# A two-layer encoder trunk: pooling groups by falling width, second tile's sums later, copies dealt out

### What is the reference?

```python
POOL_WINDOWS = (2, 4, 8, 16)

def pool_mixer(h, w_in, w_group, scale, w_out):
    u, z = jnp.split(h @ w_in, 2, axis=-1)
    ...   # means[g]: trailing mean of group g of u (256 channels) over POOL_WINDOWS[g] frames
    pooled = (jnp.stack(means, axis=2) - uf).astype(h.dtype)
    mixed = jnp.einsum('bsgc,gcd->bsgd', pooled, w_group).reshape(B, S, D_MODEL) * scale
    return (mixed * jax.nn.silu(z)) @ w_out

def reference(x, p, ...):
    for i in range(DEPTH):
        if i < N_A:
            h = rms_norm(x, a_norm[i])
            x = x + pool_mixer(h, a_w_in[i], a_w_group[i], a_scale[i], a_w_out[i])
        else:
            ...   # k, v from rms_norm(x, kv_norm) @ w_kv; q, z from rms_norm(x, b_norm[j]) @ b_w_in[j]
            o = stick_breaking_attention(q, k_sh, v_sh)
            ...
            x = x + (o * jax.nn.silu(z)) @ b_w_out[j]
        x = x + (p[i] @ ple_w[i]) * jax.nn.sigmoid(x @ ple_gate_w[i])
    return x
```

### Which lines change?

The pooling groups of layer 0 are permuted to the widths 16, 8, 4, 2; the weights and scales are permuted with them on the host. In the first tile, the squares and sums of the second tile move from groups 0 to 2 into groups 2 and 3. In both gated adds the copies of a tile's x to bf16 for tiles 2 and 3 are no longer eight in a row one tile ahead, but one behind each sigmoid of the tile before. VectorE's normed blocks of the last tile (`dve_xh1(e, 3, c)`) go in pairs ahead of takes 4 to 7, not all ahead of take 3. The first logits of the attention wait for 14 takes, not 16; the first cumulative matmul waits for all 16.

```diff
-POOL_W = (2, 4, 8, 16)
+GROUPS = (3, 2, 1, 0)
+POOL_W = (16, 8, 4, 2)
...
@@ pe_program
-                if g < 2 and tt + 1 < NTT:
-                    pe_rms(e, tt + 1, 4 * g, 7)
-                    pe_rms(e, tt + 1, 4 * g + 1, 7)
+                h = g - 2 if tt == 0 else g
+                if 0 <= h < 2 and tt + 1 < NTT:
+                    pe_rms(e, tt + 1, 4 * h, 7)
+                    pe_rms(e, tt + 1, 4 * h + 1, 7)
                 pe_group(e, tt, g)
...
-        e.wait_ge(v_f, 16)
+        e.wait_ge(v_f, 14)
         pe_qk(e, 0, 0)
@@ pe_tri
         if n >= 1:
             e.wait_ge(a_g, n)
+        else:
+            e.wait_ge(v_f, 16)
@@ act_program
-                if more and g < 3:
-                    for c in ((0, 1), (2, 3, 4, 5), (6, 7))[g]:
+
+                for c in ((), (), (0, 1), (2, 3, 4, 5, 6, 7))[g] if tt == 0 else ((0, 1), (2, 3, 4, 5), (6, 7), ())[g]:
+                    if more:
                         act_sq(e, tt + 1, c)
-                if more and g == 2:
+                if more and g == (3 if tt == 0 else 2):
                     act_rstd(e, tt + 1, 7)
-        act_copy(e, 0, 0)
-        act_copy(e, 0, 1)
+        for tt in (0, 1):
+            for c in range(NC_):
+                act_copy(e, 0, tt, c)
         for tt in range(NTT):
             for n in range(NC_):
                 if tt >= 1:
                     act_sq(e, NTT + tt - 1, n)
                 act_sg(e, 0, tt, n)
+
+                if 1 <= tt < NTT - 1:
+                    act_copy(e, 0, tt + 1, n)
             if tt >= 1:
                 act_rstd(e, NTT + tt - 1, 7)
-            if tt + 2 < NTT:
-                act_copy(e, 0, tt + 2)
...
         for tt in range(NTT):
             for n in range(NC_):
                 act_sg(e, 1, tt, n)
-            if tt + 2 < NTT:
-                act_copy(e, 1, tt + 2)
+                if 1 <= tt < NTT - 1:
+                    act_copy(e, 1, tt + 1, n)
@@ dve_program
         for t in range(16):
-            if t == 3:
-                for c in range(NC_):
-                    dve_xh1(e, 3, c)
+            if 4 <= t < 8:
+                dve_xh1(e, 3, 2 * t - 8)
+                dve_xh1(e, 3, 2 * t - 7)
@@ prep_inputs
-        "a_w_in": f(a_w_in[0]),
+        "a_w_in": f(f(a_w_in[0]).reshape(D, 2, 4, 256)[:, :, GROUPS, :].reshape(D, 2 * D)),
...
```

More of the change, by code:

```diff
@@ L372, in pe_program @@
                     pe_out0(e, tt - 1, OUT0[g][0])
-                if g < 2 and tt + 1 < NTT:
-                    pe_rms(e, tt + 1, 4 * g + 2, 7)
-                    pe_rms(e, tt + 1, 4 * g + 3, 7)
+                if 0 <= h < 2 and tt + 1 < NTT:
+                    pe_rms(e, tt + 1, 4 * h + 2, 7)
+                    pe_rms(e, tt + 1, 4 * h + 3, 7)
                 if tt > 0:
@@ L676, in act_program @@
                 act_pass2(e, t)
-        act_copy(e, 1, 0)
-        act_copy(e, 1, 1)
+        for tt in (0, 1):
+            for c in range(NC_):
+                act_copy(e, 1, tt, c)
         for tt in range(NTT):
@@ L721, in act_front, with act_copy @@
             e.activation(out=sz[g % 2][:, cl, :], in_=ps[:, (k + 1) % 4, :], func=AF.Silu).then_inc(a_uz, 1)
-    def act_copy(e, layer, tt):
-        if tt >= 2:
+    def act_copy(e, layer, tt, c):
+        if c > 0:
+            pass
+        elif tt >= 2:
             e.wait_ge(p_ple, 64 * layer + 16 * (tt - 1))
@@ L732, in act_copy @@
             e.wait_ge(p_qk, 2 * NT)
-        for c in range(NC_):
[L734 to L738, removed]
+        if layer == 0:
+            e.wait_ge(v_om, om_at['o', tt, c] + 1)
+        else:
+            e.wait_ge(v_o1, NC_ * tt + c + 1)
+        e.activation(out=PL[layer]['x1b'][tt % 2][c], in_=xap(c, tt), func=AF.Copy).then_inc(a_x1b, 1)
     def act_sg(e, layer, tt, n):
@@ L1088, in prep_inputs @@
     vecs[:, V_ANORM:V_ANORM + 8] = col(a_norm[0])
-    vecs[:, V_ASCALE:V_ASCALE + 8] = col(a_scale[0])
+    vecs[:, V_ASCALE:V_ASCALE + 8] = col(f(a_scale[0]).reshape(4, 256)[GROUPS, :].reshape(D))
     vecs[:, V_KVN:V_KVN + 8] = col(kv_norm)
@@ L1097, in prep_inputs @@
         "rc": _CONSTS[1],
-        "a_w_in": f(a_w_in[0]),
-        "a_w_group": f(a_w_group[0]).reshape(D, 256),
-        "a_w_out": f(a_w_out[0]),
+        "a_w_in": f(f(a_w_in[0]).reshape(D, 2, 4, 256)[:, :, GROUPS, :].reshape(D, 2 * D)),
+        "a_w_group": f(f(a_w_group[0])[GROUPS, :, :].reshape(D, 256)),
+        "a_w_out": f(f(a_w_out[0]).reshape(4, 256, D)[GROUPS, :, :].reshape(D, D)),
         "w_kv": f(w_kv),
```

### What does the profiler show before the change?

One profiled execution on the slowest core, in us unless ns is written; L12 is line 12 of the kernel. 1 busy time (PEld: TensorE's weight loads), 2 busy tenths in 40 slices (PEclk: granted clock), 3 DMA queues, 4 the chain that ended last, 5 costly groups with the idle time before them and its releaser, 6 DMA issues.

```text
span 1262.1 us, 21989 instructions; the slowest of 8 cores (1250.3 to 1262.1 us)
## 1 busy us (share of the span) xinstructions
PE 1085.9 (86%) x5888; PEld 445.6 (35%) x5888; DVE 937.9 (74%) x1208; ACT 883.6 (70%) x1215; POOL 189.1 (15%) x229
## 2 busy tenths in 40 slices
PE   3379898898796988988989989989989887898998
PEld 1124343343343333343343343343343342233443
DVE  2086767632354799999999999999999999995332
ACT  2043241235664899999999989989989989886332
POOL 4003545434430000000000000000000001001335
PEclk9689999998899999999999999999999998898999
DMA  9996667650001000000000000000000001900223
GB/s 160 195 209 142 148 152 158 139 129 9 9 1 35 9 10 14 13 10 18 10 10 18 10 9 18 18 1 18 17 10 10 1 2 16 144 1 9 84 76 125
DMA packets 83990, 68.36 MB, mean 54 GB/s; under 512 B 39200, under 2 KB 66848, under 8 KB 83872
## 3 DMA queue, kind: packets, MB, share of 16 engines
q1 hardware_dynamic: 67504, 50.70, 15.6%
q0 software_dynamic: 16368, 16.25, 9.2%
HBM read 66.41 MB, written 16.78 MB: 66 GB/s over the span
## 4 chain that ended last, share of the span: by engine, by line
PE 46%; ACT 17%; issue 15%; DVE 15%; DMA 4%; POOL 1%; DVEq 1%; ACTq 1%; SPq 1%; POOLq 0%
PE ps L503 8%; ACT E L798 7%; PE ps L529 5%; PE ps L457 5%; PE ps L577 5%; PE ps L592 4%; PE ps L563 4%; PE ps L617 4%; ACT spb L805 3%; PE ps L483 3%; DVE ab L1037 3%; PE ps L581 3%; ACT lnv L783 3%; DVE sAB L923 3%; DMA Win<-a_w_in 2%
## 5 line engine op out<-in xcount | busy, mean ns | idle before, releaser
L798 ACT ACTIVATE E<-ps 128x1024 f32<-128x1024 f32 (+1 forms) x320 | 306.5, 958 | 15.3 <-PE ps L581 11.8
L1031 DVE SCALAR_TENSOR_TENSOR ab<-E,gb 128x1024 bf16<-128x1024 f32 (+1 forms) x160 | 178.2, 1114 | 22.1 <-ACT gb L813 18.2
L1021 DVE SCALAR_TENSOR_TENSOR E<-E,U 128x1024 f32<-128x1024 f32 (+1 forms) x160 | 178.5, 1116 | 17.4 <-ACT E L798 3.8
L1037 DVE TENSOR_TENSOR ab<-E,gb 128x1024 bf16<-128x1024 f32 (+1 forms) x160 | 177.3, 1108 | 0.0
L805 ACT ACTIVATE spb<-E 128x1024 bf16<-128x1024 f32 (+1 forms) x160 | 159.4, 996 | 11.6 <-DVE E L1021 10.4
L813 ACT ACTIVATE gb<-ps 128x1024 f32<-128x1024 f32 (+1 forms) x160 | 152.6, 954 | 20.9 <-DVE ab L1037 14.4
L577 PE MATMUL ps<-QT,KT 64*128 64x512 bf16 (+1 forms) x640 | 120.1, 366 | 47.1 <-ACT E L798 39.1
L457 PE MATMUL ps<-xh,Win 128*128 128x512 bf16 x512 | 122.3, 397 | 11.9 <-DMA Win<-a_w_in 8.8
L617 PE MATMUL ps<-ab,Vt 128*64 128x512 bf16 (+1 forms) x704 | 125.4, 368 | 2.7 <-DVE ab L1031 2.2
L592 PE MATMUL ps<-spb,cstb 128*128 128x256 bf16 (+1 forms) x384 | 89.4, 328 | 33.2 <-ACT spb L805 30.5
L323 POOL DMA_DIRECT2D xh<-b_w_out x1 | 0.9, 939 | 702.1 <-PE ps L617 702.1
(11 more groups left out here) (94 smaller groups left out, 1572.2 us busy)
## 6 DMA issues: line engine op xcount, KB each, us to landing
xT_sb<-xT SPq DMA_DIRECT2D x32, 256.0 KB, 11.0
wst<-w_kv SPq DMA_DIRECT2D x64, 128.0 KB, 3.5
wst<-b_w_in SPq DMA_DIRECT2D x64, 128.0 KB, 3.3
outT<-xT_sb SPq DMA_DIRECT2D x32, 256.0 KB, 2.3
Win<-a_w_in POOLq DMA_DIRECT2D x8, 512.0 KB, 28.1
Wout<-a_w_out POOLq DMA_DIRECT2D x1, 2048.0 KB, 71.6
Wgate<-ple_gate_w POOLq DMA_DIRECT2D x1, 2048.0 KB, 88.1
wscr_k<-wsb SPq DMA_DIRECT2D x32, 64.0 KB, 2.7
```

The lines of the kernel that those rows point to most:

```text
L798: e.activation(out=dst[:, :, lo:TT], in_=ps[:, 0:2, lo:TT], func=AF.Exp).then_inc(a_e, 1)
L1021: e.scalar_tensor_tensor(E1[n % 2][:, :, lo:TT], E1[n % 2][:, :, lo:TT], 1.0, U0[:, :, lo:TT], ALU.add, ALU.mult).then_inc(v_p, 1)
L1031: e.scalar_tensor_tensor(ab[1][:, :, lo:TT], E1[n % 2][:, :, lo:TT], -1.0, gb[:, :, lo:TT], ALU.add, ALU.mult).then_inc(v_as, 1)
L1037: e.tensor_tensor(ab[0][:, :, lo:TT], E0[n % 3][:, :, lo:TT], gb[:, :, lo:TT], ALU.mult).then_inc(v_ae, 1)
```

### How fast was the old version?

| | |
|---|---|
| median of 3 runs | 1266.02 us |
| the profiled execution's own time | 1263.18 us |
| its span on the slowest core | 1262.1 us |
| spans of the 8 cores | 1250.3 to 1262.1 us |
| busy: PE, DVE, ACT, POOL | 1085.9, 937.9, 883.6, 189.1 us (86, 74, 70, 15%) |
| chain that ended last | PE 46%, ACT 17%, issue 15%, DVE 15%, DMA 4%, POOL 1% |

### Did it help?

The kernel now needs 0.61% less time.

The changed kernel takes 1257.82 us in the median where the kernel before took 1262.03 in the same comparison, 4.2 us more. The ratio of the comparison is 0.9939, 95% interval 0.9911 to 0.9967. So the changed kernel is a little faster, by 0.6%, and not by the 1.9% of the forecast; 1242 us with 1234 to 1252 was predicted. In two later comparisons, on two other chips, the ratio is 0.991 (0.9875 to 0.9945) and 0.9912 (0.9887 to 0.9937). Executions in which a whole die was disturbed, or which took over 1.5% more than the fastest of the same kernel, are left out of all ratios.

A forecast was written before the change was run, and what follows sets the result against it. Layer 0 bound by loads, then TensorE and VectorE in turns, then GpSimd; its gated add by ScalarE holding TensorE. Terms -7.8 - 5.5 - 8.5 + 1.4 + 0.5 - 3 - 1 = -23.9 gave 1242 us, range 1234 to 1252.

The forecast's parts named there:

- Cores at one clock: All cores, layer 0: the sum used the slowest core's rows and had no term for a lower clock.
- Fewer us until the last group of layer 0: Layer 0 mixing: 15 to 20 us less on TensorE, but GpSimd's load-paced scaling lets adds begin only about 7.8 earlier.
- later sums: Layer 0, first tile: with the second tile's sums later, TensorE computes the third group meanwhile; part of 15 to 20 us.
- falling widths: Layer 0 tile ends: short pooling stands where the 16-wide one stood in the chain; part of 15 to 20 us.
- The gated add: Layer 0 boundaries: copies dealt out cost one sigmoid and one copy, about 1.4 us; minus 5.5 and 8.5, plus 0.5.
- Normed blocks dealt out: Layer 1 takes: dealing them out frees most of a 3.34 us VectorE run that holds a take; minus 3 us.
- Earlier first logits: Layer 1 attention start: first logits waiting for fewer takes gain 1 us.
- Last boundary: Layer 1 gated add: the last boundary, free of gaps before, gains a wait for a sigmoid and copy; plus 1.4 us.

### Why was the prediction wrong?

The main cause of the measured outcome, only 0.6% faster, is that the slowest core was one of a pair held at a granted clock of 0.81 from about 72 to 230 us. The six cores at full clock span 1244.0 us in the mean, the pair 1253.0: 9 us. Of the 7 executions of the changed kernel that enter the ratio 6 have such a pair, and these take 1254.6 to 1259.6 us; the one without takes 1247.35 us, which lies in the predicted range. On a third chip the changed kernel took 1248.0 us without a pair and 1256.7 with one. The second cause is the sum itself: even the cores at full clock gained 12.7 us and not the 23.9 of the forecast. They ended 6.7 us earlier at the first add of layer 0, won 10.2 us in its gated add, and lost 4 us behind it.

The Trainium skill, "TensorE: Matmul & The Clock Gate", Part 1, "Seeing it yourself", tells of a peak-current limiter that takes a whole die to 13/16 of the clock once three of its cores run dense matmuls. The 0.81 of the rows agrees with 13/16. That it takes the whole die doesn't agree: cores 6 and 7 of the same die stay at 1.00 while cores 4 and 5 are at 0.81.

The steps of the forecast, one by one:

- **Cores at one clock.** The sum took the slowest core's rows as those of any core and foresaw no loss of clock in layer 0. This is the single step that weighs most, some 9 to 10 us. The other 11 us are in the terms that follow. (1242 was reckoned from 1266.02 us for the kernel before, which took 1262.03 in the comparison itself.)
- **Fewer us until the last group of layer 0.** The forecast saw 15 to 20 us less on TensorE, of which a cap by GpSimd's weight scaling would leave 7.8. The measured 6.7 us is near that, but by luck. In the changed kernel GpSimd waits for TensorE's last group on all eight cores, 2.26 to 14.27 us, so the cap was not reached: TensorE and VectorE themselves gained only these 6.7 us at most. A cap does lie close behind. With the sums back in their old place TensorE's last group came earlier, and on four of eight cores the adds began right behind the last scaled block, at 259.6 to 263.0 us. The size of 7.8 us was read from one core, where GpSimd waited 4.35 us; the eight cores before waited 3.78 to 13.73 us.
- **Where the 15 to 20 us went: later sums.** They were to fill a stand-still of 16 us in the first tile with the third group. They did, and TensorE then stood still for the fourth group's weights. The sums, now behind the last group, gave their root later than VectorE needs it. With the sums put back in their old place the first add starts at 261.7 us, against 263.3 with the later sums on the same chip; on another chip it is 259.3 against 264.8.

This is the timeline of TensorE in the first tile, changed kernel, core 5: the third group is done at 53 us, and the fourth starts at 64, when its weights are there:

```profile
46.44 7.07 PE L460 MATMUL ps<-xh,Win 128*128 128x512 bf16 x32
...
64.34 1.87 PE L460 MATMUL ps<-xh,Win 128*128 128x512 bf16 x4 [9.97 <-DMA Win<-a_w_in]
```

- **Where they went: falling widths.** On a core at full clock the second tile lasted 55.9 us before (from 92.13 to 148.07, the starts of the dense runs of two tiles' projections) and 55.2 after (87.24 to 142.41); the third 53.3 and 53.4. The wide pooling no longer holds the tile's end, but it holds its start, and VectorE's work per tile is the same. The widths still are worth 3 to 6 us up to the first add: with the sums later it starts at 263.3 us with them and 269.4 in the old order on one chip, and at 264.8 and 268.1 on another. On the core above, 4.9 of the 6.3 us by which its first add comes earlier are there when the second tile's dense run starts.

These are the waits of TensorE for VectorE on core 0, before at the end of the second tile and after near its start:

```profile
138.39 0.38 PE L471 MATMUL ps<-pooled,Wg 128*128 128x512 bf16 x1 [3.00 <-DVE y L954]
```

```profile
109.44 1.89 PE L486 MATMUL ps<-y,Wout 128*128 128x512 bf16 x8 [2.07 <-DVE y L964]
...
161.04 2.64 PE L486 MATMUL ps<-y,Wout 128*128 128x512 bf16 x8 [2.71 <-DVE y L964]
```

- **The gated add.** The mechanism was right: copies behind each sigmoid leave one wait of 1.30 us at a boundary (1.4 was forecast), and the add of layer 0 is 10.2 us shorter. The term was 13.5 us (5.5 and 8.5, less 0.5), so it was mis-sized by 3.3. In part that is because the rows came from a core whose matmuls were slow at both boundaries: it and four others took 87.4 to 87.7 us from first to last add, the other three 84, and all take 76 now. The remaining 2 us on that core are not traced.
- **Normed blocks dealt out.** A take is one of the 16 steps at the start of layer 1 in which a projected block is evicted. The forecast took 3.34 us of the chain, VectorE at the normed blocks of the last tile, as a hold of a take, and saw 3 us less. The stage from the last add to the first matmul with V grew by 2.2 us instead. Ahead of the eight blocks VectorE had idled, and the factor from ScalarE that take 3 needs was done at 378.93 us, 0.4 us before the blocks were; that is all that they held. On core 2, from which the forecast's row came, it is 0.4 us as well. Dealt out, the last pair stands behind the seventh take, and TensorE waits for it ahead of the tenth (takes are numbered from 0). With the blocks put back, the stage takes 60.2 us, not 62.0.

The timeline of VectorE before (core 3), and then of VectorE and TensorE after (core 3):

```profile
373.77 0.75 DVE L1008 SCALAR_TENSOR_TENSOR QT<-ps,qgain,lnv 128x512 bf16<-128x512 f32 x1 [3.92 <-ACT lnv L783]
374.44 4.89 DVE L903 TENSOR_TENSOR xh<-xT_sb,U 128x512 bf16<-128x512 f32 x8
379.25 0.74 DVE L1008 SCALAR_TENSOR_TENSOR QT<-ps,qgain,lnv 128x512 bf16<-128x512 f32 x1
```

```profile
368.97 1.28 DVE L913 TENSOR_TENSOR xh<-xT_sb,U 128x512 bf16<-128x512 f32 x2
...
370.62 2.41 PE L532 MATMUL ps<-xh,wsl_k 128*128 128x512 bf16 x8 [3.18 <-DVE xh L913]
```

TensorE's wait of 3.18 us, and matmuls at 2.41 us for eight behind it where 1.89 is usual, are new. A part of it is won back, as later takes wait less.

- **Earlier first logits.** 1 us was forecast. With only the copies and the logits changed the stage takes 60.2 us (59.8 before): no gain.
- **Last boundary.** 1.4 us more was forecast, 1.1 us came. The attention, for which the sum had no term, took 1.0 us longer; why is not traced.

What stays open is what sets off the 0.81. In the executions that enter the ratios, kernels with both the falling widths and the later sums showed a pair in 19 of 34, with one of the two parts in 1 of 19, and with neither in 4 of 42. But one chip showed none in any kernel, another had them in the kernel before as well, and over all executions on the third chip kernels with one part showed them in 6 of 18, with both in 5 of 12, and the kernel before in 0 of 23. In one kept trace the pair was held not in layer 0 but in the second gated add. The counts hint that the changed kernels have pairs more often than the kernel before; which part of the change does it, and how, is not shown.

### What carries over to other kernels?

When the metric is the slowest of several cores, read the view of all cores first, before and after: here the change gained 12.7 us on six cores, and two others at a lower clock ended 9 us behind them. Before counting a run of instructions in the chain as a hold, look when the thing that it holds would have been ready: 4.9 us of blocks held a take by 0.4 us, since what the take needs came that late anyhow. A pause that is filled with the next piece of work gains only as far as the piece after it can start, and here that waited for its weights.

### What was not expected of the hardware?

Two cores (0 and 1, 2 and 3, 4 and 5, or 6 and 7) can be granted 0.81 together while the other cores of their die have 1.00. The two fall and rise within some 0.2 us of each other. In the trace of the changed kernel it lasted from about 72 to 232 us on cores 4 and 5, and in one with the normed blocks put back from about 57 to 219 us on cores 2 and 3 and from about 30 to 192 us on cores 6 and 7: 160 to 162 us each. In a later trace of the changed kernel it set in at about 1140 us on cores 6 and 7 and lasted to the end, 127 us. Each time it set in while TensorE was at matmuls at 1.00, and the first three times it went while TensorE was at work. Matmuls of 512 columns started 0.263 us apart at 0.81 (8.40 us for 32 in the chain of core 5) and 0.216 apart at 1.00 (6.91 us for 32 in the chain of core 2), and the pair of the changed kernel ended some 9 us later for it.
